# Pooling windows by source block, and the adaLN sums one step earlier, in a transformer block on 8 cores

**Profiler page.** How to read it: one execution, slowest core, us unless ns; L and a number is a source line. 1 busy time by engine, 2 the same in 40 slices (tenths; PEclk the granted TensorE clock), 3 DMA queues, 4 the chain that set the end, 5 groups by cost and what they waited for, 6 DMA issues and landing times.

```text
span 2870.6 us, 39884 instructions; the slowest of 8 cores (2861.3 to 2870.6 us)
## 1 busy us (share of the span) xinstructions
PE 2721.8 (95%) x15444; PEld 1342.7 (47%) x15444; DVE 1058.6 (37%) x1692; ACT 721.6 (25%) x1235; POOL 167.5 (6%) x279
## 2 busy tenths in 40 slices
PE   2799989999999999999999999799999999999996
PEld 2454446666544444444444444344444444444442
DVE  2327667876242042033124116441151142033026
ACT  3323678888433000000000012142000000000012
POOL 1002320000000000000000000000000000000000
PEclk7799999999999999999999999899999999999998
DMA  9892127876543544535535448943246237228314
GB/s 216 200 180 41 30 76 250 275 255 216 123 67 66 79 75 76 80 69 83 78 68 87 79 87 175 233 74 66 49 75 108 40 68 124 51 41 138 64 35 143
DMA packets 56090, 311.29 MB, mean 108 GB/s; under 512 B 5184, under 2 KB 5728, under 8 KB 26720
## 3 DMA queue, kind: packets, MB, share of 16 engines
q0 software_dynamic: 40496, 205.71, 41.2%
q1 hardware_dynamic: 15408, 103.02, 10.7%
HBM read 475.58 MB, written 16.79 MB: 172 GB/s over the span
## 4 chain that ended last, share of the span: by engine, by line
PE 86%; DMA 5%; DVE 4%; issue 3%; ACT 2%; POOL 0%; DVEq 0%; ACTq 0%; SPq 0%; POOLq 0%; another core or an unknown queue 0%
PE ps L945 42%; PE ps L958 19%; PE ps L407 9%; PE ps L901 5%; PE ps L705 4%; PE ps L691 4%; DMA arena<-wada 2%; DMA out<-arena 1%; DMA arena<-x 1%; ACT arena L361 1%; DMA arena<-wd 1%; DVE arena L632 1%; DVE arena L712 1%; DVE arena L882 1%; PE ps L376 0%
## 5 line engine op out<-in xcount | busy, mean ns | idle before, releaser
L945 PE MATMUL ps<-arena 128*128 128x512 bf16 x5632 | 1219.8, 379 | 2.1 <-DVE arena L929 2.1
L945 PEld LDWEIGHTS ps<-arena 128*128 128x128 bf16 x5632 | 551.0, 98 | 665.8 <-issue 4.6
L958 PE MATMUL ps<-arena 128*128 128x512 bf16 x2816 | 610.9, 380 | 2.2 <-DMA arena<-wd 2.2
L954 DVE TENSOR_TENSOR arena<-ps,arena 128x512 bf16<-128x512 f32 x176 | 121.7, 692 | 1070.3 <-PE ps L945 1062.0
L953 ACT ACTIVATE arena<-ps 128x512 f32<-128x512 f32 x176 | 105.2, 598 | 1522.3 <-PE ps L945 1522.2
L958 PEld LDWEIGHTS ps<-arena 128*128 128x128 bf16 x2816 | 276.0, 98 | 335.8 <-issue 5.0
L882 DVE TENSOR_TENSOR arena<-ps,arena 128x512 f32<-128x512 f32 x320 | 220.9, 690 | 298.1 <-PE ps L958 216.0
L407 PE MATMUL ps<-arena 128*128 128x512 bf16 x1312 | 301.5, 388 | 5.8 <-DVE arena L393 5.8
L694 ACT ACTIVATE arena<-ps 128x1024 bf16<-128x1024 f32 x288 | 276.2, 1021 | 46.7 <-PE ps L691 43.7
L883 DVE TENSOR_TENSOR arena<-arena 128x512 f32<-128x512 f32 x320 | 221.6, 692 | 65.2 <-DMA arena<-x 31.8
L901 PE MATMUL ps<-arena 128*128 128x512 bf16 x1024 | 226.1, 383 | 16.0 <-DVE arena L882 16.0
(11 more groups left out here) (85 smaller groups left out, 989.7 us busy)
## 6 DMA issues: line engine op xcount, KB each, us to landing
arena<-wgu POOLq DMA_DIRECT2D x88, 1024.0 KB, 10.2
arena<-wadat SPq DMA_DIRECT2D x64, 1024.0 KB, 6.8
arena<-wd POOLq DMA_DIRECT2D x30, 1408.0 KB, 12.0
arena<-x POOLq DMA_DIRECT2D x16, 1024.0 KB, 18.0
arena<-wada POOLq DMA_DIRECT2D x8, 2048.0 KB, 31.7
arena<-x SPq DMA_DIRECT2D x16, 1024.0 KB, 10.3
arena<-wo POOLq DMA_DIRECT2D x16, 1024.0 KB, 19.5
out<-arena SPq DMA_DIRECT2D x15, 1024.0 KB, 5.8
```

Of the source, the lines that this page charges most:

```text
L945: s.op("pe", [lambda e, kc=kc, g_=g_, b=b: e.matmul(bank(b), lhsT=slot.at(g_ * 2048 + kc * 128, 128), rhs=cat_ap(kc, *cr), start=(kc == 0) ...
L954: s.op("dve", lambda e: e.tensor_tensor(out=actT.ap[:, fl, ar[0]:ar[1]], in0=bank(ub_), in1=sgb.ap, op=ALU.mult), reads=[ps(ub_), sgb.k()] ...
L958: s.op("pe", [lambda e, fl=fl: e.matmul(bank(b), lhsT=actT.ap[:, fl, t * 128:(t + 1) * 128], rhs=slot.at(fl * 512, 512), start=(fl == 0), ...
```

**Timings so far.**

| what | value |
|---|---|
| profiled execution, its own time | 2872.13 us |
| span of the slowest core (all cores 2861.3 to 2870.6) | 2870.6 us |
| PE busy | 2721.8 us (95%) |
| DVE busy | 1058.6 us (37%) |
| ACT busy | 721.6 us (25%) |
| chain that ended last: PE / DMA / DVE / ACT | 86% / 5% / 4% / 2% |
| attention sweep: first and last L712 | 437.8 and 748.9 us |
| L666, windows, in all | 368 matmuls |

**Computes.**

```python
def _pool_mixer(u, w_grp, scale):            # u (B, 2048, 1024), four groups of 256 channels
    cs = cumulative sum of u over the tokens, with a zero in front
    half = (2, 4, 8, 16) // 2                # per group
    lo, hi = clip(t - half, 0, T), clip(t + half, 0, T)
    win_mean = (cs[hi] - cs[lo]) / (hi - lo)
    pooled = (win_mean - u).astype(u.dtype)
    mixed = einsum('btgc,gcd->btgd', pooled, w_grp)
    return mixed * scale

mod_lat = silu(c) @ w_ada + b_ada            # six vectors of 2048: adaLN shifts, scales, gates
hx = rmsnorm(x) * (1 + sc_m) + sh_m
pool, q, k, v = split(hx @ w_in)             # q: 8 heads, k and v: 2 heads, of 128
attn = softmax(rope(q) rope(k_all)^T / sqrt(128)) v_all      # 2048 queries, 2304 keys
x = x + g_m * (concat(pool_mixer(pool), attn) @ w_out)
x = x + g_f * swiglu(rmsnorm(x) * (1 + sc_f) + sh_f)         # hidden width 5632
out = rmsnorm(x)
```

**Modification.** The bands of a group are stored as three rows of 144 columns (8 columns toward the block before, 128 of the block itself, 8 toward the block after) in place of five square matrices. Each source block is then multiplied once, with as many columns as its tokens reach in the 512 of the bank: 128 and up to 2h, where h is 1, 2, 4 or 8, or h columns for the blocks outside the 512. The matmuls add into overlapping columns of one bank. A window had 12 matmuls of 128 columns (11 at the first and last block of queries) and now has 6 (5). Of the adaLN sums of a unit, the one issued in step 4, behind the copy of the output, is issued in step 3, ahead of it.

```diff
             def window(kc, b):
                 c0 = (g % 2) * 256 + kc * 128
                 fns, rk = [], []
-                for tb in range(4):
-                    tblk = 4 * i + tb
-                    lst = [(tblk, 3 if tblk == 0 else (4 if tblk == 15 else 0))]
-                    if tblk > 0:
-                        lst.append((tblk - 1, 1))
-                    if tblk < 15:
-                        lst.append((tblk + 1, 2))
-                    for li, (sb_, bt) in enumerate(lst):
-                        rk += Ug.k(sb_, (c0, c0 + 128))
-                        fns.append(lambda e, tb=tb, sb_=sb_, bt=bt, li=li, nl=len(lst):
-                                   e.matmul(bank(b)[:, tb * 128:(tb + 1) * 128], lhsT=Ug.ap[:, sb_, c0:c0 + 128], rhs=bands.ap[:, g * 5 + bt, :], start=(li == 0), stop=(li == nl - 1)))
+                h = w // 2
+                srcs = [sb_ for sb_ in range(4 * i - 1, 4 * i + 5) if 0 <= sb_ < 16]
+                for sb_ in srcs:
+                    lo, hi = max(128 * sb_ - h, 512 * i), min(128 * sb_ + 128 + h, 512 * i + 512)
+                    m0 = g * 640 + (1 if sb_ == 0 else (2 if sb_ == 15 else 0)) * 144 + 8 + lo - 128 * sb_
+                    rk += Ug.k(sb_, (c0, c0 + 128))
+                    fns.append(lambda e, sb_=sb_, lo=lo - 512 * i, n_=hi - lo, m0=m0, first=(sb_ == srcs[0]), last=(sb_ == srcs[-1]):
+                               e.matmul(bank(b)[:, lo:lo + n_], lhsT=Ug.ap[:, sb_, c0:c0 + 128], rhs=bandf[:, m0:m0 + n_], start=first, stop=last, skip_group_check=True))
                 s.op("pe", fns, reads=[rk, bands.k()], writes=[ps(b)])
...
-            if 0 <= si < len(steps) and steps[si][1] in ((2, 4, 7) if steps[si][0] % 2 else (2, 4)) and wn["i"] < 64:
+            if 0 <= si < len(steps) and steps[si][1] in ((2, 3, 7) if steps[si][0] % 2 else (2, 3)) and wn["i"] < 64:
                 wt_sum(wn["i"])
                 wn["i"] += 1
```

More of the change, by code:

```diff
@@ L295, in build_program @@
         bands = buf(o, [128, 20, 128], BF16); o += 5120
+        bandf = bands.ap.rearrange("p a b -> p (a b)")
         poolw = buf(o, [128, 4, 2, 256], BF16); o += 4096
@@ L1070, in _pool_consts @@
         last = inwin - np.diag(cnt_last.astype(np.float32))
-        for k, mtx in enumerate((self_, prev, nxt, first, last)):
-            cm[:, 1 + g * 5 + k, :] = mtx
+        row = np.zeros((128, 640), np.float32)
+        for k, mtx in enumerate((self_, first, last)):
+            row[:, k * 144:(k + 1) * 144] = np.concatenate([nxt[:, 120:128], mtx, prev[:, 0:8]], axis=1)
+        cm[:, 1 + g * 5:6 + g * 5, :] = row.reshape(128, 5, 128)
         pfix[:, g, 0, :] = 1.0 / cnt_first[0:8]
```

**Forecast.** In the attention sweep neither engine is full: ScalarE's exponentials wait for score matmuls late in TensorE's queue. Gains of 5.4 and 5.3 us sum to 10.7 us, giving 2861.5 us, range 2857 to 2867.5 us.

**Effect.** The edit hardly moved the run time (-0.38%).

The kernel takes 2861.27 us (median of 7 runs) against 2872.18 us before (7 runs, in turn on the same chip). The ratio is 0.9962, with a 95% interval of 0.9951 to 0.9973: faster by 10.9 us, or 0.38%.

The account below looks back on a forecast made before the run.

Parts of the forecast that it names:

- The earlier sum: Odd-to-even unit changes in the attention sweep: reciprocal and scaled copy start about 0.45 us sooner, 12 x 0.45 = 5.4 us.
- The second window: Step 6, no scaled-copy wait behind it: 5 or 6 matmuls replace 11, ScalarE idles less, 16 x 0.33 = 5.3 us.
- The first window: Just before the value matmuls' wait for the scaled copy: shortening it only lengthens that wait, worth nothing.
- The sum of the two: Attention sweep: earlier sum 5.4 us plus second window 5.3 us gain 10.7 us.
- Stages behind it shift unchanged: Stages after the attention sweep: they shift unchanged.
- The way to slower: Sums in neighbouring steps: late loads delay reciprocal and copy some 0.5 us at 25 boundaries, 12.5 us, ending at 2879 us.

**Why the prediction was right.**

The main cause of the 10.9 us: in the attention sweep ScalarE's exponentials wait for score matmuls that stand behind other things in TensorE's queue, and the change removed two of these delays, of nearly equal size. The exponentials stayed at 268 us busy while their idle time fell from 44.8 to 33.4 us. The mechanism and both prices came out. That the total, 2861.27 us against 2861.5 forecast, agrees to 0.2 us is luck: executions of the changed kernel range from 2859.1 to 2865.4 us.

- **The earlier sum, priced at 5.4 us: 5.6 us.** The forecast was that at a change of unit a background sum keeps VectorE from the reciprocal and the scaled copy that TensorE waits for. In the odd units VectorE stood idle in front of the copy of the output (0.96 us in the one traced), took its second sum behind that copy, and so ended the third so late that the reciprocal started 0.57 us after the matmuls that it needed. With the second sum ahead of the copy it starts 0.10 us after them, and the value matmuls follow the start of the window in front of them by 0.93 us, not 1.40: 0.47 us at 12 places is 5.6 us. With this half of the change alone the sweep went from 311.1 to 305.6 us: the 12 odd units with a third sum went from 10.22 to 9.76 us, which is what odd units without one take before and after. With no third sum and the old order it was 305.35 us. So the delay of the reciprocal by the third sum is the mechanism.
- **The second window, priced at 16 x 0.33 = 5.3 us: 5.5 us.** The forecast was that nothing hides this window, so that what it saves ScalarE gains. It shrank from 0.62 to 0.26 us (5 matmuls for 11), and ScalarE's idle stretch of 0.45 us went. With the windows alone the sweep went from 311.1 to 305.6 us on undisturbed cores, and 15 second windows lie between its ends, the sixteenth ahead of the first copy: 0.37 us each. Pricing the narrow matmuls as wide ones was a little too careful: six of them take 0.30 us, 50 ns each against 56. (Five at 56 ns are 0.28 us and not the 0.31 of the forecast; the 0.33 that it used, six matmuls fewer, is right.)
- **The first window, priced at nothing: nothing.** Put back to 11 or 12 matmuls, with the rest as changed, it left the sweep at 300.3 us against 300.35. The value matmuls behind it wait for VectorE's scaled copy, which ends at the same time either way. TensorE's wait for that copy shows it from both sides: 12.7 us on core 1 with both windows narrow, 6.1 us with the first one wide.
- **The sum of the two, 10.7 us, holds because they act at different places** of the same chain: 5.6 and 5.5 measured apart make 11.1, and the undisturbed cores with both lost 11.1 us (311.1 to 300.0).
- **Stages behind it shift unchanged:** the slowest core's span fell by 10.9 us with the sweep, and from the last scaled copy to the end the median core takes 2116.6 us before, 2117.7 us after, among cores that differ by 7 us.
- **The way to slower, late loads holding VectorE, exists but is small.** It was priced at 12.5 us. Before, the sums wait for their loads 0.5 us at most in all on any core; after, 0.8 to 7.2 us, and no core lost more than 2.3 us of sweep. On core 2, whose sweep is the longest of the eight, 302.3 us, they wait 6.5 us, and all that it lost lies in one even unit, of 11.83 us where other cores take 9.59. There two sums waited 2.22 and 1.18 us for their loads, one of them took 3.12 us in place of 2.28 while a GpSimd copy ran, and TensorE then waited 2.10 us for the reciprocal. How the loss divides between loads and copy no run isolated.

VectorE's waits of that core, total us, times, longest:

```profile
DVE arena L633 <- DMA arena<-wadat: 6.5, 8, 2.2
```

**What to carry to other kernels.**

Matmul time saved in front of a wait that another engine ends is worth nothing: look, for each place where the work shrinks, at what the next instruction in the queue waits for, and count only the places where the answer is that queue itself. An engine that is busy 37% of the span can still end a wait, by a long low-priority instruction issued just ahead of a short urgent one; moving another long one into an idle gap gave half of this gain, and cost at most some 2 us on the cores where its load came late. Before such background work is spread thinner, see what its last piece holds up at the end: with the third sum left out the kernel took 2901.2 us, because the loads of the output weights are issued behind the last sum.

**What the runs showed of the hardware that was not expected.**

**A VectorE sum and a GpSimd copy don't run at the same time; the one that starts first holds the other up until it ends.** With the windows changed and the sums in their old place, the copy starts 0.05 us ahead of the sum on core 7 and 0.25 us behind it on core 0. Core 7, whose sweep is 310.7 us:

```profile
500.63 3.66 POOL L645 COPY arena<-arena 128x2048 f32<-128x2048 f32 x1 [5.20 <-DMA arena<-grow]
500.68 5.77 DVE L633 SCALAR_TENSOR_TENSOR arena<-arena 128x2048 f32<-128x2048 f32 x1
...
507.49 0.61 PE L704 MATMUL ps<-arena 128*128 128x129 bf16 x8 [4.49 <-DVE arena L711]
```

Core 0, whose sweep is 305.7 us:

```profile
500.97 2.28 DVE L633 SCALAR_TENSOR_TENSOR arena<-arena 128x2048 f32<-128x2048 f32 x1
...
501.22 5.55 POOL L645 COPY arena<-arena 128x2048 f32<-128x2048 f32 x1 [6.07 <-DMA arena<-grow]
```

On core 7 the sum starts 0.05 us behind the copy and takes 5.77 us in place of 2.28: 3.49 us more, almost the copy's 3.66. Since the reciprocal stands behind that sum, TensorE waits 4.49 us. On core 0 the sum is first, keeps its 2.28 us, and the copy takes 1.9 us longer, about what was left of the sum. On cores 3 and 4 the sum starts 0.45 and 0.27 us behind the copy and takes 5.36 and 5.55 us. These three cores lost 4.6 to 5.1 us of sweep, core 7 3.5 us in this unit and 1.6 us in the next. So a shift of 0.3 us of one engine can cost a core 5 us once.

The Trainium skill's page "SBUF — State Buffer", section "Who interferes with whom", says that a VectorE instruction with two inputs in SBUF contends with a GpSimd instruction that reads SBUF, that the port pair the two engines share is an exclusive lock, and that the order of issue decides which of them blocks. The two traces agree, in both orders: 3.49 us added to the sum, 1.9 us to the copy.

**Streams of matmuls with a new weight load each run at 56 ns for 128 columns** (11 in 0.62 us before the change), and six of which two have 8 columns, the others 136 or 144, take 50 ns in the mean. Timeline of the kernel after, core 5, a window of the widest bands (six matmuls in 0.30 us):

```profile
687.26 0.44 PE L665 MATMUL ps<-arena 128*128 128x8 bf16 x6
...
687.56 0.61 PE L704 MATMUL ps<-arena 128*128 128x129 bf16 x8
```

The Trainium skill's page "TensorE: Matmul & The Clock Gate", section "Back-to-back issue gap", gives about 81 ns as the sustained pace of pairs of weight load and matmul at 128 columns, and N / 2.4 + 2.5 ns, 55.8 ns at 128 columns, for an isolated matmul at the full clock. The trace, 56 ns a pair at a granted clock of 1.00, agrees with the second and not with the first.
